# A 31-tap depthwise convolution as dense products over a polyphase token layout, in an eight-core decoder layer

## The edit

The tokens of a core are laid out by time modulo 16: pass i holds the phases 2i and 2i+1, for all 256 blocks of 16 tokens, and the host permutes x and the output to fit. For 8 channels at a time the convolution has 8 channels x 16 phases on the partitions and blocks along the free dimension; the 31 taps become three 128x128 banded matrices (blocks n, n+1 and n+2), applied as three products of 256 columns (`conv_quad`). The matrices are built on VectorE from taps and a mask (`tw_build`). The input goes through DRAM (`u0d`) and is gathered back into the new layout (`ci_load`); the output, now of all times at once, is written to DRAM in float32 (`ud`) and read back pass by pass (`u_load`). So the whole convolution runs ahead of pass 0, woven into the last two of the eight input stages and the first `stage_S1A`. The short convolution takes its neighbours from other phases: the products C*v of the last phases are made first (in the first `stage_S1A`), and pass 7 has only the B products left. `conv`, `spread`, `conv_taps` are gone; buffers of the passes share memory with those of the front.

```diff
+PH = 16
+BN = TOK // PH
+NB = BN + 2
+GC = 128 // PH
+NQ = 32
...
+    u0d = nc.dram_tensor("u0d", [8, NPASS, 128, 2, NB], BF16).ap()
+    ud = nc.dram_tensor("ud", [8, 128, PH, BN], F32).ap()
...
+        def ci_load(keep):
+            while len(pend) > keep:
+                i, j = pend.pop(0)
+                src = u0d[j, i].rearrange("c a n -> (c a) n").rearrange("(g q) n -> q g n", q=16)
+                S.dma("sp", cisem[j], ci[j][16 * i:16 * i + 16, :, :], src,
+                      reads=[("u0d", i, j)], writes=[("ci", j, i)])
...
+        def tw_build(q):
+            n, r = q // 2, tw_of(q)
+            src = wr[n % 2][:, 4 * (q % 2):4 * (q % 2) + 4, :].rearrange("p g (b o) -> p (g b) o", o=PH)
+            tten("dve", tw[r].rearrange("p (b c o) -> p b c o", c=GC, o=PH),
+                 src[:, :, None, :].to_broadcast([128, 12, GC, PH]),
+                 cmk[:, None, :, None].to_broadcast([128, 12, GC, PH]), ALU.mult,
+                 reads=[("wr", n % 2), "cmk"], writes=[("tw", r)])
...
+        def conv_quad(q, slots):
+            j, r = q // 4, tw_of(q)
+            for half in range(2):
+                b = nb()
+                g0 = 4 * (q % 4) + 2 * half
+
+                def fn(e, b=b, g0=g0, half=half, j=j, r=r):
+                    last = None
+                    for g in range(2):
+                        for k in range(3):
+                            o = ((2 * half + g) * 3 + k) * 128
+                            last = e.matmul(ps[b][:, BN * g:BN * g + BN], lhsT=tw[r][:, o:o + 128],
+                                            rhs=ci[j][:, g0 + g, k:k + BN], start=(k == 0), stop=(k == 2))
+                    return last
+                S.op("pe", fn, reads=[("ci", j, i) for i in range(8)] + [("tw", r)], writes=[("ps", b)])
+                n = rt("os", slots)
+                for g in range(2):
+                    act(osl[n][:, g, :], ps[b][:, BN * g:BN * g + BN], AF.Identity,
+                        reads=[("ps", b), "cst"], writes=[("os", n, g)],
+                        bias=cbv[:, 16 * j + g0 + g:16 * j + g0 + g + 1])
+                rel(b)
+                dst = ud[j].rearrange("c o n -> (c o) n").rearrange("(g q) n -> q g n", q=128)
+                S.dma("sp", ossem[n], dst[:, g0:g0 + 2, :], osl[n],
+                      reads=[("os", n, 0), ("os", n, 1)], writes=[("ud", j, g0 // 2)])
+
+        def u_load(i, j):
+            S.dma("sp", usem[j], u[:, j, :], ud[j][:, 2 * i:2 * i + 2, :],
+                  reads=[("ud", j, x) for x in range(8)], writes=[("u", j)])
...
+        def taps(i, j):
...
+            tsc("dve", sg, old, w[0], None, ALU.mult, None, reads=oid + ["cst"], writes=[kid])
+            if 0 < i < F7 and i % 2 == 1:
+                stt(sg, cv_pair(j)[:, 1:3, :], w[1], sg, ALU.mult, ALU.add, reads=oid + nid + [kid], writes=[kid])
+            else:
+                for a, src in enumerate((old[:, 1, :], new[:, 0, :])):
+                    stt(sg[:, a, :], src, w[1], sg[:, a, :], ALU.mult, ALU.add,
+                        reads=oid + nid + [kid], writes=[kid])
+            stt(sg, new, w[2], sg, ALU.mult, ALU.add, reads=nid + [kid], writes=[kid])
...
+        def stage_S1A(i, each, first=False):
+            n = 0
+            for half in range(2):
+                if i < F7:
+                    for j in range(4 * half, 4 * half + 4):
+                        if j % 2 == 0:
+                            s = w_next(A0 + j // 2)
+                        if first:
+                            cv_halo(j, s)
+                            cv_unit(F7, j, s, xm(F7))
+                        cv_unit(i, j, s, xm(i))
+                        if j % 4 < 2:
+                            taps(i, j)
+                        each(n)
+                        n += 1
                 else:
...
+                    taps(i, 4 * half)
+                    taps(i, 4 * half + 1)
+                s = w_next(A0 + 4 + half)
+                for j in range(4 * half, 4 * half + 4):
+                    b_unit(i, j, s, xm(i))
+                    if j % 4 < 2:
+                        taps(i, j + 2)
+                    else:
+                        each(n)
+                        n += 1
...
+            q = [3 * max(0, j - 2), 3 * max(0, j - 1)]
+            for n, k in enumerate((6, 7)):
+                bv, bgk = nb(), nb()
+                F_mm(k, j, bv, bgk)
+                F_gate(k, j, bv, bgk)
+                if n == 0 and q[1] > q[0]:
+                    tw_build(q[0])
+            for m in range(q[0] + 1, q[1]):
+                tw_build(m)
+            conv_to(q[1], 4 if j < 5 else 8)
+            u0_to(max(0, q[1] // 4 - 1), 0)
...
+        def first_each(n):
+            q = min(NQ, done["q"] + 3)
+            for m in range(done["q"], q):
+                tw_build(m)
+            conv_to(q, 8)
...
+            elif n == 9:
                 stC.finish(0)
             else:
-                take(lnc_tasks, 2 if j < 6 else 1)
+                take(lnc_tasks, 4)
...
-                if i + 1 < HY:
-                    if j in (1, 3, 5):
-                        conv(i + 1, j // 2, stC)
-                elif not last:
-                    if j in (0, 3):
-                        conv(i + 1, j // 3, stC)
-                        conv_taps(i + 1, j // 3, 0, 3)
-                    if j in (1, 4):
-                        conv_taps(i + 1, j // 3, 3, KD)
-                    if j in (2, 5):
-                        conv_sums(i + 1, j // 3, stC)
+                if not last:
+                    u_load(i + 1, j)
+                    if j > 0:
+                        conv_sums(j - 1, stC)
...
+                fast = i + 1 == F7
+                ln1_tasks = [(lambda e_=e_, R=R, fast=fast: ln1_apply(R, e_, "dve" if fast and e_ % 3 != 2 else "pool"))
+                             for e_ in range(8)]
+
+                def s1a_each(n, i=i, stM=stM):
+                    if n == 0:
                         stM.finish(0)
                     else:
-                        take(ln1_tasks, 2 if j < 3 else 1)
...
+                        take(ln1_tasks, 1)
...
+                stage_S1A(i + 1, s1a_each)
```

More of the change, by code:

```diff
@@ L70, in _waits @@
                 add(self.buf_w[b])
[L71 to L75, removed]
+        for w in writes:
+            for b in [w] + self.under.pop(w, []):
+                if b in self.buf_w:
+                    add(self.buf_w[b])
+                for tok in self.buf_r.get(b, {}).items():
+                    add(tok)
         out = []
@@ L170, in build_nc @@
-        un = [sb(f"un{i}", [128, NW], BF16) for i in range(NUN)]
+        cv7 = sb("cv7", [128, 8, 2, NB], BF16)
+        twd = [sb(f"twd{i}", [128, 4 * 3 * 128], BF16) for i in range(2)]
+        wr = [sb(f"wr{i}", [128, 8, 3 * PH], F32) for i in range(2)]
+        u0h = sb("u0h", [128, 8, PH, 2], BF16)
+        hsm = [sb(f"hsm{i}", [128, HL], F32) for i in range(2)]
+        cmk = sb("cmk_s", [128, GC], F32)
+        cbv = sb("cbv_s", [128, 128], F32)
         cwa = sb("cwa_s", [128, 8, KA], F32)
-        pv = sb("pv_s", [128, 7, 8], F32)
+        pv = sb("pv_s", [128, 6, 8], F32)
@@ L173, in build_nc @@
         ones = sb("ones", [128, 128], BF16)
+        low = sb("low", [128, 35 * T], F32)
+        mid = sb("mid", [128, 24 * T], BF16)
         ps = [st.enter_context(nc.psum_tensor(f"ps{i}", [128, T], F32)) for i in range(8)]
[L176 to L182, removed]
@@ L183, in build_nc, with carve @@
-        cwb = sq[1][:, 0:8 * 4 * KS].rearrange("p (j k) -> p j k", k=4 * KS)
+        place = {}
+        at = {"low": 0, "mid": 0}
+        def carve(name, n, width, dt):
+            size = 4 if dt is F32 else 2
+            area, unit = (low, 4) if name in LOW else (mid, 2)
+            key = "low" if name in LOW else "mid"
+            o = at[key]
+            at[key] += n * width * size
+            for k in range(n):
+                place[(name, k)] = (key, o + k * width * size, o + (k + 1) * width * size)
+            v = area[:, o // unit:(o + n * width * size) // unit]
+            if key == "low" and dt is BF16:
+                v = v.bitcast(BF16)
+            return v.rearrange("p (a n) -> p a n", n=width)
@@ new lines, in build_nc @@
+        LOW = ("u", "sq", "sumS", "sumQ", "sbf", "mu", "rstd", "xft", "bx", "res")
+        u = carve("u", 8, T, F32)
+        sq, sumS, sumQ = ([v[:, k, :] for k in range(2)] for v in
+                          [carve(n, 2, T, F32) for n in ("sq", "sumS", "sumQ")])
+        sbf = [v for v in [carve("sbf", 2, T, BF16)] for v in (v[:, 0, :], v[:, 1, :])]
+        mu, rstd = ([v[:, k, :] for k in range(2)] for v in [carve(n, 2, T, F32) for n in ("mu", "rstd")])
+        xv = carve("xft", 4, T, F32)
@@ new lines, in build_nc @@
+        xft = [xv[:, k, :] for k in range(4)]
+        bx = carve("bx", 8, T, BF16)
+        res = carve("res", 8, T, F32)
+        cvr = carve("cvr", 16, T, BF16)
+        apre = carve("apre", 8, T, BF16)
+        CW = 16 * NB
```

(156 more changed lines are left out.)

321 lines of the change are left out of this document (129 added, 192 removed).

## The computation

```python
p = x @ w_in        # columns [B_a | C_a | v_a | val_b | gate_b | g_a | g_b], each 1024 wide
y_a = (b_a * conv3_causal(c_a * v_a)) @ w_out_a
u = val_b * sigmoid(gate_b)
u = conv31_causal(u) + conv_b_bias          # depthwise, 1024 channels, 31 taps
y_b = silu(layernorm(u)) @ w_out_b
merged = sigmoid(g_a) * y_a + sigmoid(g_b) * y_b
x1 = layernorm(alpha * x + merged @ w_o)
out = layernorm(alpha * x1 + relu(x1 @ w_up)**2 @ w_down)    # D_FF = 4096
```

## The kernel as it stood

| | |
|---|---|
| median of 3 runs | 2211.45 us (2211.08 to 2587.3) |
| profiled execution | 2216.9 us, span of the slowest core 2215.2 us |
| spans of the 8 cores | 2183.5 to 2215.2 us |
| TensorE busy | 2140.1 us (97%), 11,570 products |
| VectorE, ScalarE, GpSimd busy | 1070.7, 909.1, 651.4 us |
| DMA | 413.38 MB, 187 GB/s on average |
| taps on VectorE (`u<-un,cwn_s,u`) | 224 of 874 ns, 195.9 us |
| copies for the taps on TensorE (`rep<-u0d`) | 256 transfers of 135.0 KB |
| TensorE waiting for weights (`wsl<-wbf`) | 26.2 us in 7 waits, the longest 7.3 us |
| TensorE waiting for the first weights (`h<-wblk`) | 18.1 us in 3 waits |

### Profiler output for the unedited kernel

The page is one execution under the profiler, slowest core; times in us unless marked ns, Lnnn a source line. Parts: engine busy times, 40 slices in busy tenths (PEclk is TensorE's granted clock), DMA queues, the critical chain, the costliest instruction groups (busy, mean ns, idle before and its releaser), DMA issues.

```text
span 2215.2 us, 33915 instructions; the slowest of 8 cores (2183.5 to 2215.2 us)
## 1 busy us (share of the span) xinstructions
PE 2140.1 (97%) x11570; PEld 976.2 (44%) x11570; DVE 1070.7 (48%) x1453; ACT 909.1 (41%) x1442; POOL 651.4 (29%) x551
## 2 busy tenths in 40 slices
PE   6999999899989999989999999999999999999998
PEld 2444444344434444434444444444444444444457
DVE  2211263722347033632478546863677466743704
ACT  1111232364325623455335623472346334552373
POOL 1000040514414054512443044504450443131232
PEclk9999999999999999999999999999999999999999
DMA  9998659899789998787866657575657565535466
GB/s 145 138 154 131 167 174 171 228 172 178 182 234 190 203 217 176 199 212 198 239 202 190 188 174 220 164 208 180 195 174 212 177 190 191 177 136 182 158 209 228
DMA packets 114888, 413.38 MB, mean 187 GB/s; under 512 B 14624, under 2 KB 61984, under 8 KB 74784
## 3 DMA queue, kind: packets, MB, share of 16 engines
q1 hardware_dynamic: 89280, 301.05, 45.4%
q0 software_dynamic: 15072, 91.30, 25.2%
q10 hardware_dynamic: 10368, 18.88, 2.3%
HBM read 452.07 MB, written 58.79 MB: 231 GB/s over the span
## 4 chain that ended last, share of the span: by engine, by line
PE 82%; DMA 11%; DVE 3%; issue 1%; ACT 1%; POOL 1%; SPq 1%; DVEq 0%; ACTq 0%; POOLq 0%
PE ps L283 77%; DMA wsl<-wbf 5%; PE ps L444 4%; DMA wbf<-wsl 3%; DMA wsl<-wblk 2%; DVE sgt L306 1%; POOL u L293 1%; DMA cwn_s<-cwn 1%; DMA u0d<-cvb 1%; SPq L113 1%; DMA cwa_s<-cwa 0%; DVE cwrep L293 0%; ACT tA L289 0%; DVE cvb L293 0%; DMA rep<-u0d 0%
## 5 line engine op out<-in xcount | busy, mean ns | idle before, releaser
L283 PE MATMUL ps<-xbf,wsl 128*128 128x512 bf16 x2624 | 590.2, 382 | 21.6 <-DMA wsl<-wbf 16.2
L283 PE MATMUL ps<-bx,wsl 128*128 128x512 bf16 x2560 | 575.1, 381 | 12.9 <-DMA wsl<-wbf 10.0
L283 PE MATMUL ps<-h,wsl 128*128 128x512 bf16 (+1 forms) x2752 | 543.6, 360 | 1.8 <-ACT h L289 1.1
L289 ACT ACTIVATE tA<-ps 128x512 f32<-128x512 f32 x448 | 262.7, 593 | 399.5 <-PE ps L283 366.4
L283 PEld LDWEIGHTS ps<-xbf,wsl 128*128 128x128 bf16 x2624 | 254.0, 98 | 339.0 <-issue 43.1
L283 PEld LDWEIGHTS ps<-bx,wsl 128*128 128x128 bf16 x2560 | 247.8, 98 | 326.1 <-issue 34.8
L283 PEld LDWEIGHTS ps<-h,wsl 128*128 128x128 bf16 x2752 | 268.5, 98 | 273.2 <-issue 2.5
L293 POOL TENSOR_TENSOR u<-u,mu 128x512 f32<-128x512 f32 (+1 forms) x74 | 101.3, 1368 | 513.1 <-ACT mu L289 512.9
L283 PE MATMUL ps<-xbf,h 128*128 128x512 bf16 x1024 | 229.7, 387 | 20.8 <-DMA h<-wblk 18.1
L293 POOL TENSOR_TENSOR res<-res,mu 128x512 f32<-128x512 f32 x112 | 165.0, 1473 | 210.8 <-ACT mu L289 210.7
L289 ACT ACTIVATE sq<-res 128x512 f32<-128x512 f32 x112 | 70.2, 630 | 350.3 <-DVE res L306 309.9
(11 more groups left out here) (67 smaller groups left out, 1350.4 us busy)
## 6 DMA issues: line engine op xcount, KB each, us to landing
wsl<-wbf SPq DMA_DIRECT2D x227, 1024.0 KB, 6.0
wsl<-wblk POOLq DMA_DIRECT2D x37, 1024.0 KB, 15.2
rep<-u0d SPq DMA_DIRECT2D x256, 135.0 KB, 4.7
wbf<-wblk POOLq DMA_DIRECT2D x20, 1024.0 KB, 20.8
yblk<-res ACTq DMA_DIRECT2D x56, 256.0 KB, 5.5
xbf<-xblk POOLq DMA_DIRECT2D x13, 1024.0 KB, 14.7
wbf<-wsl SPq DMA_DIRECT2D x12, 1024.0 KB, 10.8
xft<-xblk POOLq DMA_DIRECT2D x32, 256.0 KB, 7.3
```

The source lines that it names most:

```text
L283: last = e.matmul(bank_ap, lhsT=l, rhs=r, start=(start and idx == 0), stop=(stop and idx == n - 1))
L289: S.op("act", lambda e: e.activation(out=out, in_=in_, func=func, bias=bias, scale=scale), reads=reads, writes=writes)
```

## Forecast, written ahead of the run

The prediction took TensorE to bound the kernel nearly everywhere. Its terms: 2211 - 68 (convolution) - 10 (weight waits) + 24 + 10 (normalization stalls) + 12 (stores) + 3 (clock) = 2182 us, put at 2180, range 2140 to 2222.

## On the chip

The edit cost 5.0% of the run time.

The kernel became slower: 2327.72 us, the median of 9 runs (lowest 2316.77), against 2214.64 us of 10 runs of the kernel before. The ratio is 1.050, 95% interval 1.048 to 1.053. Runs in which one die had a lower clock are left out of every ratio here.

What follows compares the result with a forecast made beforehand.

Steps and rivals of the forecast that it cites:

- TensorE busy everywhere, so its products are what counts: Whole kernel: TensorE busy 60.00 of 60 us in the projection stage, 200.00 of 200 us in late passes; its time and new waits count.
- The convolution would save 68 us on TensorE: Convolution: 1,792 products of 110.2 us removed, 384 of 256 columns added at 0.11 us each, 42 us; net minus 68 us.
- the lower clock after the stalls: Front of the kernel: 3 us added for a lower clock after the stalls.
- Fewer waits for weights, 10 us: Passes: 2 MB read per pass in place of about 4.3 MB; of 26 us of weight waits perhaps 10 go.
- The stall ahead of the MLP of the last pass but one, 24 us: Last pass but one: some 37 us of VectorE work against 14 us of products, so TensorE waits about 24 us.
- The same ahead of pass 0, 10 us: Ahead of pass 0: normalization after the last projections, 21 us of VectorE against 12 us of TensorE, plus 10 us.
- 12 us for DMA in the front: During the convolution: 16.8 MB of float32 stores, beside weights and gathers, hold up the 4 output slots; 12 us added.
- The strongest way to the other side: DMA-bound front: 25 MB at 193 GB/s half uncovered, TensorE stalls 65 us and more, about 2235 us; slower by over 2%: 0.08.

## Looking back

### Why the prediction was wrong

**The outcome and its main cause.** The forecast was 2180 us, a little faster; the kernel took 2327.72 us, 5.0% more than before. The main cause is that the stores and gathers of the convolution input share the DMA engines with the casts (weights and x, float32 to bfloat16) in the input stages. TensorE waited 104 us for them before 320 us, 52.9 us of it in one wait ahead of the first convolution product. With only the ten background casts of weights taken out of those stages, 32 us of these waits were left and the kernel took 2267.0 us. While casts were pending, the SyncE queue got one packet for each cast packet: 240 against 241 from 95 to 110 us, and 367 against 367 from 90 to 114 us of the kernel before. A cast packet of 8,192 bytes occupies an engine for about 1.1 us, and all packets of the cast queue for 0.98 us on average (883 packets, 90.2% of 16 engines in 60 to 120 us). One channel tile of one pass needs 128 packets of 1,032 bytes for its store and 256 of 516 bytes for its gather, and the trace has 16 short packets of 4 bytes besides for each transfer. That is 26 packets for each of the 16 engines, an estimate of 25.5 us from these figures; it took 26 us, where TensorE produces a tile in 3.5 us. The 23 buffers filled, and the gathers arrived late: in the wait of 52.9 us itself (265 to 318 us) no cast packet moved any more, and the SyncE queue worked off what had piled up, 18 stores and 19 gathers. The Trainium skill, page "DMA: Bandwidth & Descriptors", section "Queues, rings and completion order", says that each DMA engine takes turns between its queues at the granularity of packets, and puts a packet at some 9 to 17 descriptors. The turns agree with the equal counts. Their length comes out shorter here, in packets of the profile, each of which is one row: even in 2 us the counts match (27 to 27 from 96 us and 22 to 22 from 100 us of the kernel before, on 16 engines), which speaks for turns of a single row.

**TensorE busy everywhere, so its products are what counts: right for the passes, not for the front.** From pass 0 on, the kernel became 89 us faster. The front became 200 us slower: 70 us of it are products that moved there or run at a lower clock, and 130 us are idle time.

**The convolution would save 68 us on TensorE: 52 us.** The products went from 110.2 to 58.1 us, not to 42. Twelve in a row take 1.48 us at full clock, 0.123 us each and not the 0.11 us assumed, which makes 47 us. The other 11 us are mostly the lower clock after the stalls, for which the prediction had put 3 us: the first 24 products, behind the wait of 52.9 us, take 4.70 us, at a granted clock of 0.50, the lower of its two levels (1.2 GHz), from 318.0 to 321.5 us.

**Fewer waits for weights, 10 us: 20.6 us** (26.2 to 5.6 us). Right in kind, forecast at half of what came.

**The stall ahead of the MLP of the last pass but one, 24 us: 30.5 us.** Right in mechanism, a quarter too small. With two thirds of the gated-convolution stage moved to the front, VectorE's tap chains and the normalization stand alone between two stretches of TensorE. No run took this stall away; it is read from the trace. In this stretch of 1985 to 2017 us (busy us of TensorE, its weight loads, VectorE, ScalarE and GpSimd, then granted clock, DMA share, GB/s) VectorE is busy for 25 of 32 us and TensorE for 1.5:

```profile
1985.00:2017.00 32.00, 1.53 (x7) 0.48 (x5) 25.10 (x39) 13.37 (x18) 4.44 (x3) 0.59 0.09 33
```

**The same ahead of pass 0, 10 us: 7.3 us** (5.6 us just ahead of the first product of pass 0 and 1.7 us behind its first eight). Right in kind.

**12 us for DMA in the front: this term failed, and with it the forecast.** It was put on the float32 output stores and their 4 slots, and those did no harm: ScalarE waited 6.6 us for them in all. The cost lay one step earlier, on the input side: 104 us, for which the sum had nothing. The prediction had read a DMA share of 1.01 in the kernel before from 120 to 180 us, but counted the new transfers in bytes. What ran short was turns. A store of before was 9 packets of 0.06 us or less on each engine. At one turn each beside the casts that is some 9 us (an estimate), more than the 3.5 us of TensorE; short stretches with few cast packets (538 of SyncE's queue against 39 from 84 to 88 us) and 24 buffers carried the kernel through. The change made it 26 turns.

**The strongest way to the other side: right in kind, too mild.** It said that a DMA-bound front would cost 65 us, for 2235 us, by 25 MB at 193 GB/s. The front did starve, but at 111 to 128 GB/s between 120 and 300 us. Bytes were not the limit: with the same bytes in larger packets the time of one tile fell from 26 to about 11 us. That brought the kernel only to 2310.6 us: 11 packets for each engine, short ones included, are still about 11 us at the 0.98 us of a cast-queue packet.

**Left out: the matrix builds, 31.5 us.** The prediction has no term for them. Each is 1.75 us of VectorE. The kernel queues a build on VectorE behind the gate of the products that have just ended, so TensorE waits about 2 us, and up to 6.9 us where two builds follow three tap chains; 10 waits in all. With only 7 of the 32 built, and 14 of the 16 loads of tap values left out with them, the kernel was 27 us faster in one pair of runs and 31 us in another.

**The sum.** TensorE's busy time fell by 50.2 us and its idle time rose by 161.2: 104 for the starved front, 31.5 for the builds, 30.5 and 7.3 for the two normalization stalls, 16.2 for waits on the sums of the layer norms in passes 0 to 4, minus 20.6 for weights and 4.7 for the copies of before, which makes 164.

**What the runs ruled out.** It is not the order of the SyncE queue alone: when up to 14 gathers in place of 2 could be owed before SyncE waited for a store, the kernel took 2319.5 us, and the kernel before with such waits put in took 2224.3 us beside 2219.4. It is not the landing of the gathers on 16 partitions (2324.1 us on 128). Larger packets and 14 owed gathers together gave 2315.2 us. Open is the last third. With the background casts gone, 29 us of waiting for the gathers stayed, and 32 us with 14 owed as well. The casts themselves are not in these waits: one cast packet moved in the first, none from 210 to 240 us in the second. In the second, 13 owed gathers fell due in a row, and the small packets of stores and gathers alone kept the engines 90.4% busy; in the first it was 59.7%, with the limit of 2 in place. Which change would take this third away was not tried.

### What to carry to other kernels

Where a stage casts in the background, price a new transfer there by the turns it needs, packets per DMA engine times the duration of a cast packet, and compare that with the time in which the compute produces one; here a store of 9 packets per engine hid behind short pauses of the casts and 24 buffers, and a store and gather of 26 did not. Keep a round trip through DRAM out of such a stage, or the casts; moving the casts alone gave back 61 of the 113 us. And look at what an engine runs between two products: builds of 1.75 us held TensorE up for 31.5 us although VectorE was busy for only 40% of the time.

### What was not expected of the hardware

- Two DMA queues with work pending were served one for one (1322 to 1319, 1084 to 1083, 955 to 954, 367 to 367 packets), with packets of 8,192 bytes at about 1.1 us on one side and of 516 to 1,032 bytes at 0.04 to 0.06 us on the other, or some of 8,256 bytes among them. In such a stretch the share of moved bytes is no measure of what a queue can get: 2.74 MB against 0.33 MB at equal turns.
- Beside the casts the issue instructions themselves stretch when many transfers are outstanding: a DMA issue of 0.3 us took up to 30.04 us, so that taking away the semaphore wait in front of it gained little (2319.5 us in place of 2327.7).
